# The first feed-forward's down projection in groups of seven block products

**Profile.** The page is one execution under the profiler, slowest core; times in us unless marked ns, Lnnn a source line. Parts: engine busy times, 40 slices in busy tenths (PEclk is TensorE's granted clock), DMA queues, the critical chain, the costliest instruction groups (busy, mean ns, idle before and its releaser), DMA issues.

```text
span 821.8 us, 15034 instructions; the slowest of 8 cores (819.5 to 821.8 us)
## 1 busy us (share of the span) xinstructions
PE 801.7 (98%) x6086; PEld 768.9 (94%) x6086; DVE 526.0 (64%) x810; ACT 418.7 (51%) x669; POOL 341.6 (42%) x323
## 2 busy tenths in 40 slices
PE   7999999999999999999999999999999999999998
PEld 6999999989999999999999999999999988878886
DVE  3443465777726499888888886202322587689997
ACT  5542322555644343666666666222222476687875
POOL 2644464536535543645444452644474355110000
PEclk7999999999999999999999999999999999999999
DMA  8531222100114220333333334443333151999995
GB/s 247 158 102 53 77 68 87 53 1 27 52 31 125 79 77 27 104 103 103 104 104 103 104 103 122 122 122 126 98 97 93 50 176 42 301 343 336 329 331 177
DMA packets 29264, 101.78 MB, mean 124 GB/s; under 512 B 3362, under 2 KB 3618, under 8 KB 29090
## 3 DMA queue, kind: packets, MB, share of 16 engines
q1 hardware_dynamic: 28656, 99.46, 39.2%
q10 hardware_dynamic: 540, 1.37, 0.5%
HBM read 100.29 MB, written 0.52 MB: 123 GB/s over the span
## 4 chain that ended last, share of the span: by engine, by line
PE 64%; DVE 11%; ACT 3%; issue 2%; POOL 1%; DVEq 0%; ACTq 0%
PE PS L492 21%; PE PS L493 21%; PE PS L494 21%; POOL lo_ring L1689 1%; DVE tmp_x L2125 1%; DVE lo_ring L1840 1%; DVE stat L2005 1%; PE PS L799 1%; DVE t_lo L2143 1%; DVE b_lo L2143 1%; ACT hi_ring L1201 0%; DVE up_in L2114 0%; DVE tmp_t L2132 0%; DVE stat L2366 0%; DVE tmp_t L2136 0%
## 5 line engine op out<-in xcount | busy, mean ns | idle before, releaser
L1201 ACT ACTIVATE hi_ring<-raw_ring 128x1024 fp32r<-128x1024 f32 (+1 forms) x100 | 102.8, 1035 | 197.0 <-PE PS L494 194.9
L1689 POOL TENSOR_TENSOR lo_ring<-raw_ring,hi_ring 128x256 fp32r<-128x256 f32 (+1 forms) x148 | 118.1, 826 | 101.1 <-ACT hi_ring L1201 101.1
L492 PE MATMUL PS<-x_hi,lo_ring 128*128 128x264 f32 x416 | 122.0, 293 | 4.3 <-DVE x_lo L1828 2.1
L494 PE MATMUL PS<-x_hi,hi_ring 128*128 128x264 f32 x416 | 119.5, 287 | 0.0
L493 PE MATMUL PS<-x_lo,hi_ring 128*128 128x264 f32 x416 | 119.4, 287 | 0.0
L1683 POOL TENSOR_TENSOR lo_ring<-raw_ring,hi_ring 128x1024 fp32r<-128x1024 f32 (+1 forms) x33 | 77.0, 2337 | 100.5 <-ACT hi_ring L1201 100.5
L493 PE MATMUL PS<-u_lo,hi_ring 128*128 128x264 f32 x352 | 100.2, 285 | 0.0
L494 PE MATMUL PS<-u_hi,hi_ring 128*128 128x264 f32 x352 | 99.9, 284 | 0.0
L492 PE MATMUL PS<-u_hi,lo_ring 128*128 128x264 f32 x352 | 99.7, 283 | 0.0
L2082 DVE TENSOR_TENSOR hT<-hT,PS 128x528 f32<-128x528 f32 x16 | 11.3, 705 | 121.1 <-PE PS L494 121.1
L492 PEld LDWEIGHTS PS<-x_hi,lo_ring 128*128 128x128 f32 x416 | 79.5, 191 | 5.9 <-DVE x_lo L1828 3.5
(11 more groups left out here) (325 smaller groups left out, 2372.0 us busy)
## 6 DMA issues: line engine op xcount, KB each, us to landing
raw_ring<-in_weights SPq DMA_DIRECT2D x126, 512.0 KB, 3.8
late_hi<-in_weights SPq DMA_DIRECT2D x24, 512.0 KB, 9.9
late_lo<-in_weights SPq DMA_DIRECT2D x24, 512.0 KB, 10.2
raw_ring<-in_weights SPq DMA_DIRECT2D x12, 384.0 KB, 3.2
hT<-in_hT SPq DMA_DIRECT2D x8, 264.0 KB, 7.7
key_table<-in_key_rope ACTq DMA_DIRECT2D x1, 1060.0 KB
y<-y_out SPq DMA_DIRECT2D x2, 256.0 KB, 2.0
line<-in_line_rope SPq DMA_DIRECT2D x1, 264.0 KB, 11.1
```

Of the source, the lines that this page charges most:

```text
L492: T.matmul(out, a_lo, b_hi, start=first, stop=False, skip_group_check=onto)
L494: return T.matmul(out, a_hi, b_hi, start=False, stop=last, skip_group_check=onto)
L1201: A.activation(parts_of(n)[0], raw_of(n), ACT.Copy).then_inc(w_rounded, 1)
L1689: done = G.tensor_tensor(parts_of(n)[1][:, at], raw_of(n)[:, at], parts_of(n)[0][:, at].bitcast(F32), ALU.subtract)
```

**Old kernel.**

| what | value |
|---|---|
| median of 3 runs (lowest, highest) | 825.62 us (824.2, 839.29) |
| the profiled execution's own time | 823.56 us |
| its span, slowest core (all cores) | 821.8 us (819.5 to 821.8) |
| granted TensorE clock of that core, mean | 0.994 |
| PE busy | 801.7 us (98%), 6086 matmuls |
| DVE busy | 526.0 us (64%) |
| ACT busy | 418.7 us (51%) |
| POOL busy | 341.6 us (42%) |

**Task.**

```python
def swiglu(h, w1, w3, w2):
    return (jax.nn.silu(h @ w1) * (h @ w3)) @ w2      # 1024 -> 2816 -> 1024

for l in range(DEPTH):
    ...
    h = h + mla_conv_mixer(hn, ...)                   # l = 0; grouped-query attention for l = 1
    h = h + swiglu(rms_norm(h, ffn_norm_g[l]), ffn_w1[l], ffn_w3[l], ffn_w2[l])
```

**Patch.** The down projection becomes 12 groups in the form that the up projection has. A group has two output chunks, and the inner dimension is cut into three parts of 4, 3 and 4 pairs of u chunks; each part is added to h by itself. The first part's four groups stand between the up groups of pair 4 and those of pair 5, the other two parts behind all up groups. A pair of u is kept as seven blocks of 264 (three of its own blocks and four sums, made by GpSimd), each with hi and lo, in seven slots. The product of silu and up, its rounding and its splits are issued inside the next groups. The products held by ScalarE are added to h by GpSimd, the rest straight from PSUM by VectorE. The keys of layer 1 take their first three token tiles in chunks 0 to 3, 4 to 5, and 6 to 7, and other buffers and banks move to fit.

```diff
-PAIRS = (FC - PLAIN) // 2
-GROUPS = 2 * PAIRS
+PAIRS = FC // 2
+SHARED = (range(0, 4), range(4, 7), range(7, PAIRS))
+
+
+def sequence():
+
+    def ups(pairs):
+        return [("up", p, w) for p in pairs for w in range(2)]
+
+    def downs(part):
+        return [("down", part, q) for q in range(KC // 2)]
+    return ups(range(PLAIN // 2, 5)) + downs(0) + ups(range(5, PAIRS)) + downs(1) + downs(2)
+
+
+SEQUENCE = sequence()
+GROUPS = len(SEQUENCE)
...
+        U_SLOTS = 6
+        u_homes = [("U", 7 * LEN * i) for i in range(U_SLOTS)] + [("E", 0)]
+        u_hi = [over(f"u_hi{i}", [7, HALF], F32R, base, at) for i, (base, at) in enumerate(u_homes)]
+        u_lo = [over(f"u_lo{i}", [7, HALF], F32R, base, at + 7 * HALF) for i, (base, at) in enumerate(u_homes)]
+        u_sum = [over(f"u_sum{i}", [4, HALF], F32, base, at + 10 * HALF) for i, (base, at) in enumerate(u_homes)]
+
+        def u_slot(p):
+            return p % U_SLOTS if p < PAIRS - 1 else U_SLOTS
...
+            def u_operand(p, which):
+                return u_hi[u_slot(p)][:, which, :], u_lo[u_slot(p)][:, which, :]
+
+            def fast_product(g, bank, slot, half, which, first):
+
+                hi, lo = fast_slot(g, slot)
+                operands = [operand(k, which) for k in range(4)] if is_up(g) else [u_operand(p, which) for p in SHARED[SEQUENCE[g][1]]]
+                for k, (xh, xl) in enumerate(operands):
+                    at = slice(half * half_width(g) + k * P, half * half_width(g) + (k + 1) * P)
+                    done = product(PS[:, bank, 0:HALF], hi[:, at], lo[:, at], xh, xl, first and k == 0, k == len(operands) - 1, True)
                 done.then_inc(fast_used, 1)
...
                 pe.wait_ge(fast_split, 4 * g + A_DONE)
+                if not is_up(g):
+                    pe.wait_ge(u_split, 3 * (SHARED[SEQUENCE[g][1]][-1] + 1))
                 if g < 2:
                     pe.wait_ge(up_drained, 2 * PLAIN - 2 * (1 - g))
+                elif is_up(g - 2):
+                    pe.wait_ge(held, HELD[g - 2] + C21_MADE)
                 else:
-                    pe.wait_ge(held, 5 * (g - 2) + C21_MADE)
-                fast_product(a, 0, 0, b1_hi, b1_lo, True)
+                    pe.wait_ge(c_added, 3 * (g - 2) + H21_ADDED)
+                fast_product(g, a, 0, 0, 0, True)
                 if g >= 2:
-                    pe.wait_ge(c_added, 3 * (g - 2) + C11_MADE)
-                fast_product(b, 0, 1, b2_hi[:, 0], b2_lo[:, 0], True)
+                    pe.wait_ge(c_added, 3 * (g - 2) + (C11_MADE if is_up(g - 2) else H11_ADDED))
+                fast_product(g, b, 0, 1, 1, True)
...
-            def u_chunk(k):
-                return u_hi[:, k, :], u_lo[:, k, :]
-
-            for m in range(KC):
-                if m == 1:
-                    pe.wait_ge(c_added, 3 * (GROUPS - 1) + C12_MADE)
-                elif m >= 3:
-                    pe.wait_ge(h_added, KC + m - 2)
-                for i in range(3):
-                    n = NUMBER[("down0", m, i)]
-                    wait_piece(n)
-                    k0, nk = 8 * i, width(n) // P
-                    b = 2 * (m % 3)
-                    for k in range(nk):
-                        if m == 0:
-                            pe.wait_ge(u_split, k0 + k + 1)
-                        hi, lo = chunk_weights(n)(k)
-                        for g in range(2):
-                            t = slice(g * HALF, (g + 1) * HALF)
-                            uh, ul = u_chunk(k0 + k)
-                            last = product(PS[:, b + g, 0:HALF], hi, lo, uh[:, t], ul[:, t], k0 + k == 0, k0 + k == FC - 1)
-                    last.then_inc(w_used, 1)
...
-            make_keys1(0)
+            pe.wait_ge(c_added, 3 * (GROUPS - 2) + H21_ADDED)
+            for chunks in (range(4), range(4, KC - 2), range(KC - 2, KC)):
+                for j in range(3):
+                    make_keys1(j, chunks)
...
+            def round_u_blocks(p):
+                act.wait_ge(u_ready, u_ready_value(p))
+                if p >= U_SLOTS:
+                    act.wait_ge(fast_used, 7 * (PLACE[("down", 0, KC // 2 - 1)] + 1))
+                hi = u_hi[u_slot(p)]
+                A.activation(hi[:, 0, :], uc[:, 0, 0:HALF], ACT.Copy).then_inc(u_rounded, 1)
+                A.activation(hi[:, 1:3, :], halves(uc[:, 1, :]), ACT.Copy).then_inc(u_rounded, 1)
+
+            def round_u_sums(p):
+                act.wait_ge(u_summed, 3 * (p + 1))
+                A.activation(u_hi[u_slot(p)][:, 3:7, :], u_sum[u_slot(p)][:, :, :], ACT.Copy).then_inc(u_rounded, 1)
...
+            for g in range(GROUPS):
+                kind, part, w = SEQUENCE[g]
+                last_part = (kind, part) == ("down", 2)
                 round_fast(g, 2)
                 hold(g, 0)
-                if w:
-                    silu_pair(p)
-                elif g:
-                    round_u_pair(p - 1)
+                if kind == "up" and w:
+                    silu_pair(g - 1)
+                if last_part and w:
+                    next_x(2 * w - 2)
                 if g + 1 < GROUPS:
                     round_fast(g + 1, 0)
                 else:
-                    round_piece(N_DOWN)
+                    round_piece(N_BEHIND)
                 hold(g, 1)
+                if pair_before(g) is not None:
+                    round_u_blocks(pair_before(g))
+                if pair_with_sums(g) is not None:
+                    round_u_sums(pair_with_sums(g))
                 hold(g, 2)
                 if g + 1 < GROUPS:
                     round_fast(g + 1, 3)
+                if last_part and w:
+                    next_x(2 * w - 1)
                 hold(g, 3)
...
+            def sum_u(p):
+
+                b, t = halves2(uc), u_sum[u_slot(p)]
+                pool.wait_ge(u_ready, u_ready_value(p))
+                if p >= U_SLOTS:
+                    pool.wait_ge(fast_used, 7 * (PLACE[("down", 0, KC // 2 - 1)] + 1))
+                G.tensor_tensor(t[:, 0:3:2, :], b[:, 1:4:2, :], b[:, 0:2, :], ALU.subtract).then_inc(u_summed, 1)
+                pool.wait_ge(u_summed, 3 * p + 1)
+                G.tensor_tensor(t[:, 1, :], b[:, 3, :], t[:, 0, :], ALU.subtract).then_inc(u_summed, 1)
+                pool.wait_ge(u_summed, 3 * p + 2)
+                G.tensor_tensor(t[:, 3, :], b[:, 2, :], t[:, 1, :], ALU.subtract).then_inc(u_summed, 1)
+
+            def keep_parts(g):
+
+                _, part, q = SEQUENCE[g]
+                kept = 3 * DOWNS.index(SEQUENCE[g])
+                pool.wait_ge(held, HELD[g] + V_HELD)
+                pool.wait_ge(c_added, 3 * g + H11_ADDED)
+                G.tensor_tensor(h[:, 2 * q, :], h[:, 2 * q, :], m1_and_v[:, :, :].rearrange("p b t -> p (b t)"), ALU.add).then_inc(h_kept, 1)
+                other = h[:, 2 * q + 1, HALF:LEN]
+                pool.wait_ge(held, HELD[g] + M5_HELD)
+                G.tensor_tensor(other, other, held_parts[2], ALU.add).then_inc(h_kept, 1)
+                pool.wait_ge(held, HELD[g] + U_HELD)
+                pool.wait_ge(h_kept, kept + M5_KEPT)
+                G.tensor_tensor(other, other, held_parts[3], ALU.add).then_inc(h_kept, 1)
...
+            sum_u(0)
+            sum_first(0)
             for g in range(GROUPS):
-                sum_first(g)
-
...
+                if g + 1 < GROUPS:
+                    sum_first(g + 1)
+                if pair_before(g) is not None:
+                    sum_u(pair_before(g))
+                if not is_up(g):
+                    keep_parts(g)
+                if PLACE[("down", 2, 0)] <= g:
+                    i = g - PLACE[("down", 2, 0)]
+                    if i == 0:
+                        pool.wait_ge(l1_in, 16 * 3)
+                    last = gain_tables(i)
+                    if i == 3:
+                        last.then_inc(gained, 1)
...
+            def split_u_blocks(p):
+                hi, lo = u_hi[u_slot(p)], u_lo[u_slot(p)]
+                dve.wait_ge(u_rounded, 3 * p + 1)
+                V.tensor_tensor(lo[:, 0, :], uc[:, 0, 0:HALF], hi[:, 0, :].bitcast(F32), ALU.subtract).then_inc(u_split, 1)
+                dve.wait_ge(u_rounded, 3 * p + 2)
+                V.tensor_tensor(lo[:, 1:3, :], halves(uc[:, 1, :]), hi[:, 1:3, :].bitcast(F32), ALU.subtract).then_inc(u_split, 1)
+
+            def split_u_sums(p):
+                dve.wait_ge(u_rounded, 3 * p + 3)
+                V.tensor_tensor(u_lo[u_slot(p)][:, 3:7, :], u_sum[u_slot(p)][:, :, :], u_hi[u_slot(p)][:, 3:7, :].bitcast(F32),
+                                ALU.subtract).then_inc(u_split, 1)
...
+            def add_h11(g, q):
+                dve.wait_ge(fast_used, 7 * g + 2)
+                if g - KC // 2 >= 0 and SEQUENCE[g - KC // 2][0] == "down":
+                    dve.wait_ge(h_kept, 3 * DOWNS.index(SEQUENCE[g - KC // 2]) + M1_V_KEPT)
+                V.tensor_tensor(h[:, 2 * q, 0:HALF], h[:, 2 * q, 0:HALF], PS[:, BANK_B[g % 2], 0:HALF], ALU.add).then_inc(c_added, 1)
+
+            def add_h12(g, q):
```

(154 more changed lines are left out.)

211 lines of the change are left out of this document (93 added, 118 removed).

**After the run.** New time over old: 1.0321, so slower.

| | before | with the change |
|---|---|---|
| median over the runs | 826.76 us | 851.71 us |
| ratio (95% interval) | | 1.0321 [1.0289, 1.0352] |
| profiled execution's own time, span | 823.56, 821.8 us | 857.14, 855.3 us |
| matmuls, PE busy | 6086, 801.7 us | 5954, 813.9 us |
| DVE busy, POOL busy | 526.0, 341.6 us | 652.8, 432.1 us |

A forecast was written before the change was run, and what follows sets the result against it. The prediction took TensorE to bound the kernel before and after the change: 825.6 us, less 16.0 for fewer matmuls, plus 2.0 for short waits, gives 811.6, so 812 us, from 808 to 820.

The forecast's parts named there:

- The saving: Down projection: 132 fewer matmuls at 0.121 us each take 16.0 us off the path that sets the end.
- The step that failed: Stage of the seven-product groups: VectorE, with its added splits, goes from 152.40 to roughly 161 of 181 us.
- The 2 us allowed for short waits of TensorE: Last four groups and three-part groups (period only 7.6 us): short waits of TensorE add 2 us.
- Nothing net at the stage's end: End of the stage: no net cost, since the keys of chunks 0 to 5 cover the last norm.
- The sentence on the slower side: Eighteen groups: GpSimd stretches VectorE's operations by 1.3, losing 25 us, about 835 us; slower by over 2% given 0.03.

**Why the prediction was wrong.**

**The saving was right.** The prediction took 132 matmuls at 0.121 us, 16.0 us. With GpSimd's added work light and the key table not loaded, the stage of the groups took 293.3 us from its first matmul on sums of the up projection's input to its last matmul of the down projection, against 309.2 before: 15.9 us.

**The step that failed: VectorE was said to go from 152 to about 161 of 181 us.** That priced its new operations by a row of before (1,252 ns for a split of 1,056 elements), left the old ones at their length, and took GpSimd's new work (three sums for each pair of u, three additions to h for each down group) for a load on GpSimd alone. In its place the runs showed that VectorE pays for what GpSimd reads. VectorE was at 60.78 of 62.00 us among the up groups. The three new splits of a pair of u, priced at 2.2 us together, took 3.6 us, and 2.4 with GpSimd's added work light. In the down groups a sum of 512 elements took 1.8 us instead of 0.69. This is the main cause of the measured outcome: with GpSimd's added work turned into fills of 64 us instead of 78, which read nothing, the kernel went from 3.2% slower to 0.9988 of the time before, 27 us back. VectorE's own new work did fit: with GpSimd's added work light VectorE was at 55.61 of 60.00 us among the up groups (93%, where 161 of 181 is 89%), and TensorE had no wait there.

**The Trainium skill on it.** "SBUF — State Buffer", section "Who interferes with whom", says that a VectorE instruction with two SBUF inputs contends with a GpSimd instruction that reads SBUF, not with one that only writes, and that one with at most one SBUF input does not contend. By that rule the fills would cost VectorE nothing and the additions from PSUM would never grow. The traces agree with both: 0.68 us for the sum of 512 elements beside fills, and 0.42 us for the addition of 264 elements from PSUM with GpSimd reading and with it filling.

**The 2 us allowed for short waits of TensorE were 23.8 us** in that stage, on the core with the shortest span. Behind four of the five longest (3.16, 2.70, 3.63 and 4.54 us, the first just ahead of the stage) TensorE came back at half clock, 0.22 us between matmuls instead of 0.12, which cost some 6 us more; behind one of 2.77 us and the shorter ones it did not. The prediction had no term for the clock. About 4 us of the stage's loss stay an estimate, most of it in how a wait is counted.

**A term was missing: the load of the key table for the next layer.** Before, it ran beside plain down products. Weights took 10.7 us to land beside it there, and TensorE did not wait. Now the weights of a group are needed earlier, for sums and splits, and beside this load they took 14.0 us to land instead of 4.5. With that load alone left out the kernel took 1.019 of the time before instead of 1.032, 11 us less. The Trainium skill, "DMA: Bandwidth & Descriptors", section "Issuing engines are not separate DMA queues", says that transfers issued by ScalarE and by SyncE run on the same engines and interleave; the table came from ScalarE's queue, the weights from SyncE's, and the table delayed them.

**"Nothing net at the stage's end" was a small miss.** With both causes taken away, what follows the last u matmul still took 185.3 us (810.3 - 625.0), against 181.1 before, so the new end of the stage costs about 4 us on that core. It is the likely reason why that run ended near 813 and not near 810 us. No run took this apart.

**The sentence on the slower side named the mechanism.** It had VectorE's operations stretched by GpSimd at 1.3 times, 25 us lost in the eighteen up groups, and 835 us in all. It was the case that came true, and was given 3%. Its evidence was in the rows: one operation of 1,056 elements at 1,788 ns beside another at 1,252. That its 25 us lie close to the 27 us that the added reads cost is in part luck: with the additions to h alone made light 15 us came back, and these stand in the down groups, which it left out. It had no term for the table load or the clock.

**What to carry to other kernels.**

When work is moved to GpSimd beside a busy VectorE (152.40 of 181.00 us here), price it as VectorE's time too, if GpSimd reads SBUF and VectorE's operations take both inputs from there: here 78 us of added reading operations on GpSimd made single operations of VectorE up to 2.7 times as long and the kernel 27 us slower. Fewer matmuls are worth their time only if the engines that feed them keep a margin, and a long wait that opens can cost again through the clock. A stage that becomes tighter also needs a new look at loads that were harmless beside it.

**What the runs showed of the hardware that was not expected.**

- The lengthening is steep. Beside GpSimd reading almost without a pause, VectorE's 512-element sum took 1.81 us instead of 0.68, and a 264-element split 0.99 instead of 0.42. It also depends on what meets: among the first up groups of the changed kernel the same sum kept its 0.68 us.
- A fill on GpSimd is short: 0.54 us for 528 columns and 0.32 us for 264, against 1.3 to 1.8 us and 0.8 to 1.6 us for its additions and differences of those sizes beside VectorE.
- Waits of much the same length did not have the same effect on TensorE's clock: 2.70 us at 409 us was followed by half clock, 2.77 us at 639 us was not.
- One load of 1,060 KB brought 512 KB loads that were issued after it from 4.5 to 14.0 us, while the core's DMA engines moved 167 GB/s between 588 and 600 us and the page has over 300 elsewhere. So it was not the bandwidth as a whole; what held the last packets no run here shows.
